# A hybrid decoder layer in fp32: raw gate and up weights with an early freed first half and two homes for the second, and another order around the first and the last weights

## The chip, the cores and the metric

The kernel runs on one core of a Trainium2 chip. The metric is the device time of one execution in microseconds; a profiled execution has its own time and a span from its first to its last instruction. TensorE multiplies matrices into PSUM, VectorE and ScalarE work element by element, GpSimd does the same from SBUF to SBUF here, and SP (SyncE) issues most DMAs. Line numbers such as L1109 are those of the kernel before.

## The reference, cut to what matters

One inference step of a decoder layer on 1024 prompt tokens and 8 x 4 sample tokens of width 1024, all in fp32: a SwiGLU FFN with half a step, a mixer (latent attention beside a convolution module), cross attention into memory tokens, a second such FFN, and a final norm. The change touches the two FFNs:

```python
def swiglu_ffn(x, g, w_gate, w_up, w_down):
    h = rmsnorm(x, g)
    return (jax.nn.silu(h @ w_gate) * (h @ w_up)) @ w_down
...
xp = xp + 0.5 * swiglu_ffn(xp, ffn1_norm[l], ffn1_w_gate[l], ffn1_w_up[l], ffn1_w_down[l])
xs = xs + 0.5 * swiglu_ffn(xs, ffn1_norm[l], ffn1_w_gate[l], ffn1_w_up[l], ffn1_w_down[l])
```

`w_gate` and `w_up` are 1024 x 2816, `w_down` is 2816 x 1024, and prompt and sample tokens are one plane of T = 1056 columns.

## The kernel before

Every fp32 operand of a matmul is split into an upper half (`w_hi`, `right_hi`, `g_hi`: the value rounded to fp32r) and a lower half (`w_lo`, ...: the rest), and `product` (L368) issues three matmuls: upper by upper (L372), lower right by upper left (L375), upper right by lower left (L376).

An FFN has 22 rows (`FF_ROWS`): row r = 2j is the gate of a pair of 128-wide chunks, row 2j + 1 the up of the same pair. A row is multiplied by Strassen's scheme in the form of Winograd: 7 steps (`STEPS`) of 24 matmuls of 264 columns instead of 8 blocks. The left operands come from the raw weights of the row, which lie in `w_raw` in two halves: a11 and a21 in the first (contraction planes 0 to 3), a12 and a22 in the second (planes 4 to 7). Steps 0, 2 and 6 take a11, a12 and a22 themselves. Steps 1, 4, 3 and 5 take sums that GpSimd makes (`make` in `left_sides`, L1105): S1 = a21 + a22, S2 = S1 - a11, a12 - S2, and a11 - a21. S2 is kept in `s2_keep`. For each step ScalarE then makes the upper half (`left_highs`, L1097) and GpSimd the lower one (`low`, L1109); "low 1" below is the lower half of step 1. TensorE's step p waits for low p. The halves of a step lie in one of four homes, 0 1 2 3 0 1 2 (`HOMES`), so step 5 uses the home of step 1; `left_free` (L1072) is the wait for the step that used a home last. For step 1 of a row that is step 5 of the row before:

```python
elif r:
    eng.wait_ge(*self.steps_done(r - 1, (4, 5, 6, 3)[p]))
```

The order on each engine is written out by hand, with semaphores. GpSimd goes through a row in the order S1, low 0, S2, low 1, low 2, a12 - S2, low 3, low 4, a11 - a21, low 5, low 6. SP loads the first half of the next row when low 5 is done and the second when low 6 is (`unit` in `loads`, L939), and between a gate row's loads and the up row's it stores the pair of chunks before (`store`, L956), which waits for VectorE's last multiplication of that pair. ScalarE copies the PSUM banks of steps 0 and 1 into the quarters of `gate_row` or `up_row` (L1174, L1179). VectorE adds the other steps to them (`add`, L1248: eight additions a row, the seventh of two quarters in SBUF, the others with PSUM), multiplies each half row by the norm's factors (`scaled`, L1266 for gate, L1268 for up) and an up row also by the silu of the gate (L1271). The first half row can be multiplied after step 4, the second after step 6.

Around the rows: the tokens are turned on TensorE and copied into `x_res` by ScalarE and VectorE (L2252, L2565); the right operands' sums and halves (T1 to T4, `right_hi`, `right_lo`) are made by VectorE and ScalarE while the first row begins; SP issues the first gate weights after all tokens. Behind the rows, the g chunks come back from HBM in pieces (`piece`), ScalarE makes `g_hi` (L1189), VectorE `g_lo` (L1276), and the down products begin with the six chunks of group 0.

## Time and profile before

| what | value |
|---|---|
| three runs | 2762.13, 2763.75, 2767.27 us, median 2763.75 |
| profiled execution | 2761.08 us, its span 2759.3 us |
| granted TensorE clock, mean | 0.969 of full speed |
| TensorE busy | 2541.6 us, 92% of the span |
| VectorE busy | 1402.6 us, 51% |
| ScalarE busy | 833.1 us, 30% |
| GpSimd busy | 1163.4 us, 42% |
| rows of FFN 1 and 2 | some 50 to 468 and 1946 to 2468 us |

Busy time is the union of an engine's instructions; a matmul's record of 0.28 us overlaps the next, which starts 0.12 us later. A row of a view gives the start and the duration of an instruction, and in brackets how long its engine was idle before it and what ended that, as the profiler infers it.

### The profile page before, as it was taken

Reading aid. Unit: us, or ns where it says so; the run is one execution under the profiler, and the core shown is the slowest. Engines: PE = TensorE matmul, PEld = TensorE weight load, DVE = VectorE, ACT = ScalarE, POOL = GpSimd, SP = SyncE. Lnnn points to the kernel's source line nnn. Section 1 sums busy time; section 2 is a strip of 40 time slices with the busy share of each in tenths; the row PEclk is TensorE's granted clock in tenths of the full one; section 3 lists DMA queues with packets and bytes.
Section 4 is the critical chain, followed back from the end, with each engine's and each line's share of the span. In section 5 each row is a group of like instructions: output and inputs, shape, how many; then the busy total and the mean of one; then the engine's idle time right before and its main releaser. Section 6 shows DMA issues by size and latency. Waiting matters only on the chain.

```text
span 2759.3 us, 44292 instructions
## 1 busy us (share of the span) xinstructions
PE 2541.6 (92%) x18006; PEld 2367.6 (86%) x18006; DVE 1402.6 (51%) x1826; ACT 833.1 (30%) x1555; POOL 1163.4 (42%) x756
## 2 busy tenths in 40 slices
PE   4899999989999988999999999999889998989998
PEld 4898888889999966887677899889789898979998
DVE  7644444443364236885863572344844444463336
ACT  5332323220021023554543330241533233330104
POOL 3566666645443323001120232002466666664452
PEclk7899999999999988999999999999999999999999
DMA  2112121242213112103453411331021212141312
GB/s 88 62 62 77 62 77 61 77 142 86 90 46 126 45 36 61 50 1 139 183 223 126 162 39 38 137 139 46 16 78 61 77 62 77 62 158 49 134 43 82
DMA packets 170933, 233.16 MB, mean 85 GB/s; under 512 B 9768, under 2 KB 148105, under 8 KB 165174
## 3 DMA queue, kind: packets, MB, share of 16 engines
q1 hardware_dynamic: 164657, 191.01, 21.3%
q0 software_dynamic: 3584, 37.75, 3.5%
q10 hardware_dynamic: 2573, 2.82, 0.3%
q8 instruction: 74, 1.21, 0.2%
q14 instruction: 45, 0.37, 0.0%
HBM read 191.45 MB, written 36.31 MB: 83 GB/s over the span
## 4 chain that ended last, share of the span: by engine, by line
PE 39%; POOL 10%; ACT 5%; DMA 4%; DVE 3%; issue 3%; ACTq 0%; SPq 0%; POOLq 0%; DVEq 0%
PE ps L372 6%; PE ps L376 6%; PE ps L375 6%; POOL w_lo L1109 6%; POOL w_lo L1105 2%; PE ps L1826 2%; PE ps L1852 2%; DMA w_raw<-in_ffn_w_up 2%; PE ps L1892 2%; DMA w_raw<-in_ffn_w_gate 2%; POOL s_keep L1105 2%; ACT w_hi L1097 1%; PE ps L1838 1%; PE ps L1946 1%; PE ps L2018 1%
## 5 line engine op out<-in xcount | busy, mean ns | idle before, releaser
L372 PE MATMUL ps<-right_hi,w_hi 128*128 128x264 f32 x2464 | 717.9, 291 | 117.2 <-POOL w_lo L1109 114.9
L376 PE MATMUL ps<-right_hi,w_lo 128*128 128x264 f32 x2464 | 705.9, 286 | 0.0
L375 PE MATMUL ps<-right_lo,w_hi 128*128 128x264 f32 x2464 | 705.8, 286 | 0.0
L372 PEld LDWEIGHTS ps<-right_hi,w_hi 128*128 128x128 f32 x2464 | 468.5, 190 | 137.4 <-issue 43.3
L375 PEld LDWEIGHTS ps<-right_lo,w_hi 128*128 128x128 f32 x2464 | 470.3, 191 | 0.2
L376 PEld LDWEIGHTS ps<-right_hi,w_lo 128*128 128x128 f32 x2464 | 469.9, 191 | 0.0
L1615 POOL CAST w_hi<-w_raw 128x1024 fp32r<-128x1024 f32 x104 | 111.6, 1073 | 768.8 <-PE ps L372 534.1
L372 PE MATMUL ps<-g_hi,w_hi 128*128 128x352 f32 x1056 | 346.3, 328 | 19.3 <-DVE g_lo L1276 11.3
L376 PE MATMUL ps<-g_hi,w_lo 128*128 128x352 f32 x1056 | 343.4, 325 | 0.0
L375 PE MATMUL ps<-g_lo,w_hi 128*128 128x352 f32 x1056 | 342.9, 325 | 0.0
L1617 POOL TENSOR_TENSOR w_lo<-w_raw,w_hi 128x1024 fp32r<-128x1024 f32 x104 | 283.9, 2730 | 8.3
L1323 DVE SCALAR_TENSOR_TENSOR x_res<-ps,x_res 128x352 f32<-128x352 f32 x192 | 99.2, 522 | 283.6 <-PE ps L376 282.0
L372 PE MATMUL ps<-h_hi,w_hi 128*128 128x352 f32 x720 | 235.6, 327 | 5.8 <-issue 4.7
L1097 ACT ACTIVATE w_hi<-w_lo 128x512 fp32r<-128x512 f32 x132 | 83.4, 631 | 517.3 <-POOL w_lo L1105 517.3
L1248 DVE TENSOR_TENSOR up_row<-up_row,ps 128x528 f32<-128x528 f32 x154 | 104.2, 700 | 259.0 <-ACT up_row L1179 164.8
L1248 DVE TENSOR_TENSOR gate_row<-gate_row,ps 128x528 f32<-128x528 f32 x154 | 104.2, 701 | 257.0 <-ACT gate_row L1179 136.6
L375 PE MATMUL ps<-h_lo,w_hi 128*128 128x352 f32 x720 | 234.2, 325 | 0.0
L376 PE MATMUL ps<-h_hi,w_lo 128*128 128x352 f32 x720 | 233.9, 325 | 0.0
L1105 POOL TENSOR_TENSOR w_lo<-w_raw 128x512 f32<-128x512 f32 x88 | 121.7, 1383 | 244.3 <-DMA w_raw<-in_ffn_w_gate 129.5
L1109 POOL TENSOR_TENSOR w_lo<-w_lo,w_hi 128x512 fp32r<-128x512 f32 x132 | 190.8, 1446 | 75.5 <-ACT w_hi L1097 72.0
L372 PEld LDWEIGHTS ps<-g_hi,w_hi 128*128 128x128 f32 x1056 | 200.6, 190 | 23.6 <-DVE g_lo L1276 14.6
L376 PEld LDWEIGHTS ps<-g_hi,w_lo 128*128 128x128 f32 x1056 | 200.9, 190 | 0.0
(329 smaller groups left out, 4613.0 us busy)
## 6 DMA issues: line engine op xcount, KB each, us to landing
g_keep<-up_row SPq DMA_DIRECT2D x22, 1056.0 KB, 4.0
g<-g_keep SPq DMA_DIRECT2D x44, 528.0 KB, 4.6
w_raw<-in_ffn_w_gate SPq DMA_DIRECT2D x44, 512.0 KB, 4.0
w_raw<-in_ffn_w_up SPq DMA_DIRECT2D x44, 512.0 KB, 4.4
w_raw<-in_ffn_w_down SPq DMA_DIRECT2D x32, 384.0 KB, 3.5
w_raw<-in_ffn_w_down SPq DMA_DIRECT2D x32, 320.0 KB, 3.1
ring<-in_cache_mem_k SPq DMA_DIRECT2D x16, 512.0 KB, 4.1
ring<-in_cache_mem_v SPq DMA_DIRECT2D x16, 512.0 KB, 5.1
```

The source lines that it names most:

```text
L372: mm = pe.matmul(out, w_hi[:, slot, c0:c0 + m], hi, start=start, stop=False)
L375: pe.matmul(out, w_hi[:, slot, c0:c0 + m], lo, start=False, stop=False)
L376: return pe.matmul(out, w_lo[:, slot, c0:c0 + m], hi, start=False, stop=stop)
L1097: act.activation(left(w_hi, p), src, ACT.Copy).then_inc(self.left_hi, 1)
L1105: pool.tensor_tensor(out, x, y, op).then_inc(self.left_made, 1)
L1109: ins = pool.tensor_tensor(left(w_lo, p), src, left(w_hi, p).bitcast(F32), ALU.subtract)
L1248: dve.tensor_tensor(out, out, other, ALU.subtract if n == 0 else ALU.add).then_inc(self.ev_done, 1)
L1323: dve.scalar_tensor_tensor(out=x, in0=ps[:, NTT * (k % 2) + tt, 0:TT], scalar=0.5, in1=x, op0=ALU.mult, op1=ALU.add).then_inc(self.x_ready, 1)
L1615: pool.tensor_copy(w_hi[:, s, :], w_raw[:, s, :]).then_inc(w_hi_done, 1)
L1617: pool.tensor_tensor(w_lo[:, s, :], w_raw[:, s, :], w_hi[:, s, :].bitcast(F32), ALU.subtract).then_inc(w_split, 1)
L1826: mm = pe.matmul(out[:, c0:c1], q_all[:, h, t * P:(t + 1) * P], k_all[:, h, c0:c1], start=True, stop=True)
L1852: mm = pe.matmul(ps[:, 6 + half % 2, (h % 4) * (V_DIM + 1):(h % 4 + 1) * (V_DIM + 1)], pt_t[:, i % 2, b * P:(b + 1) * P], v_all[:, kb, h, ...
```

## The change

`left_sides` makes the sum a11 - a21 straight behind S2, in a tile of its own (`s3_keep`), in place of making it after low 4 in the home of step 5; it is now the third sum, and a12 - S2 the fourth. The first half of `w_raw` is thereby free after the third sum and low 0, and SP loads the next row's first half then. The second half has a second home, `w_raw3`, for up rows from row 3 on; its load waits for the row that used that home last, for the half before it to have landed, and in row 3 for the roots of the norm. In the token loop SP issues the first gate weights of FFN 1 behind token 4, and ScalarE makes the left upper halves 0 and 1 behind token 6, 2 and 3 behind token 7. In the first row of both FFNs the left upper halves come in another order among the right ones. At the end of the rows ScalarE makes all six `g_hi` of group 0 ahead of the silus, and VectorE makes their `g_lo` ahead of the last row's multiplications.

```diff
@@ -229,7 +229,9 @@
         w_lo32 = at("w_lo32", [P, 2, 1024], lo_off)
         tmp_ffn = rest + 14 * RIGHT
         up_row = at("up_row", [P, 2, T], tmp_ffn)
+        w_raw3 = at("w_raw3", [P, 1024], tmp_ffn + 36 * TT)
         s2_keep = at("s2_keep", [P, KC // 2, P], tmp_ffn + 48 * TT)
+        s3_keep = at("s3_keep", [P, KC // 2, P], tmp_ffn + 48 * TT + 2048)
         x_in = at("x_in", [P, 2, D_MODEL], h_end)
         vrows = at("vrows", [N_G, P], h_end + 8192)
         cwrows = at("cwrows", [CONV_WIDTH, CONV_DIM], h_end + 8192 + 512)
@@ -876,8 +878,12 @@
             c0 = 512 * HOMES[p]
             return buf[:, c0 // 1024, c0 % 1024:c0 % 1024 + 512].rearrange("p (k f) -> p k f", f=P)
 
-        def raws():
-            a1, a2 = (w_raw[:, s, :].rearrange("p (k f) -> p k f", f=2 * P) for s in range(2))
+        def raw_home(half, third):
+
+            return w_raw3[:, :] if half and third else w_raw[:, half, :]
+
+        def raws(r):
+            a1, a2 = (raw_home(half, r % 2 and r > 1).rearrange("p (k f) -> p k f", f=2 * P) for half in range(2))
             return a1[:, :, 0:P], a2[:, :, 0:P], a1[:, :, P:], a2[:, :, P:]
 
         class FFN:
@@ -933,7 +939,7 @@
                 g = max(i for i in range(FF_LAST + 1) if FF_STARTS[i] <= c)
                 return PIECES.index((g, (c - FF_STARTS[g]) // 2 * 2))
 
-            def loads(self, sp, first):
+            def loads(self, sp, first, parts=(True, True)):
                 def unit(n, slot, dst, src):
                     sp.wait_ge(w_split, n - 1)
                     sp.dma_start(dst, src).then_inc(w_landed[slot], 16)
@@ -941,15 +947,27 @@
                 wgr = self.wg.rearrange("(k p) f -> p k f", p=P)
                 wur = self.wu.rearrange("(k p) f -> p k f", p=P)
                 wdr = self.wd.rearrange("(c p) m -> p c m", p=P)
-                dst = [w_raw[:, s, :].rearrange("p (k f) -> p k f", f=2 * P) for s in range(2)]
 
                 def row(j, s):
+                    third = s == 1 and not (isinstance(j, int) and j == 0)
+                    r = 2 * j + s
+                    rows = self.r0 + r
+                    opening = isinstance(r, int) and r == 0
                     for half in range(2):
+                        if opening and not first:
+                            sp.wait_ge(w_split, self.u0 + half - 1)
+                        elif not opening and half == 0:
+                            sp.wait_ge(self.left_made, 4 * (rows - 1) + 3)
+                            sp.wait_ge(self.left_lo, 5 * (rows - 1) + 1)
+                        elif not opening:
+                            sp.wait_ge(w_landed[1], 16 * (self.u0 // 2 + r))
+                            if isinstance(r, int) and r == 3:
+                                sp.wait_ge(self.norm.s_rt, self.norm.ot + NTT)
+                            else:
+                                before = r - 1 if isinstance(r, int) and r < 3 else r - 2
+                                sp.wait_ge(w_split, self.u0 + 2 * before + 2)
                         src = (wgr, wur)[s][:, HQ * half:HQ * (half + 1), bass.ds(2 * P * j, 2 * P)]
-                        if isinstance(j, int) and first and j == 0 and s == 0:
-                            sp.dma_start(dst[half], src).then_inc(w_landed[half], 16)
-                        else:
-                            unit(self.u0 + 4 * j + 2 * s + half, half, dst[half], src)
+                        sp.dma_start(raw_home(half, third).rearrange("p (k f) -> p k f", f=2 * P), src).then_inc(w_landed[half], 16)
 
                 def store(j):
                     sp.wait_ge(*self.muls(j + 1))
@@ -970,9 +988,15 @@
                     u = self.ud + KC * g + m
                     unit(u, u % 2, w_raw[:, u % 2, 0:n * P].rearrange("p (c f) -> p c f", c=n), wdr[:, c0:c0 + n, m * P:(m + 1) * P])
 
-                row(0, 0)
+                if parts[0]:
+                    row(0, 0)
+                if not parts[1]:
+                    return
                 row(0, 1)
-                with sp.Fori(1, FF_PAIRS) as j:
+                row(1, 0)
+                store(0)
+                row(1, 1)
+                with sp.Fori(2, FF_PAIRS) as j:
                     row(j, 0)
                     store(j - 1)
                     row(j, 1)
@@ -1082,7 +1106,7 @@
                 eng.wait_ge(w_landed[half], 16 * (self.u0 // 2 + r + 1))
 
             def left_highs(self, act, r, ps_of):
-                a11, a12, a21, a22 = raws()
+                a11, a12, a21, a22 = raws(r)
                 made = 4 * (self.r0 + r)
                 for p in ps_of:
                     if p in (0, 2, 6):
@@ -1090,14 +1114,14 @@
                         self.left_free(act, r, p)
                         src = {0: a11, 2: a12, 6: a22}[p]
                     else:
-                        act.wait_ge(self.left_made, made + {1: 1, 4: 2, 3: 3, 5: 4}[p])
-                        src = s2_keep[:, :, :] if p == 4 else left(w_lo32, p)
-                    if p == 4:
+                        act.wait_ge(self.left_made, made + {1: 1, 4: 2, 5: 3, 3: 4}[p])
+                        src = {4: s2_keep, 5: s3_keep}[p][:, :, :] if p >= 4 else left(w_lo32, p)
+                    if p in (4, 5):
                         self.left_free(act, r, p)
                     act.activation(left(w_hi, p), src, ACT.Copy).then_inc(self.left_hi, 1)
 
             def left_sides(self, pool, r):
-                a11, a12, a21, a22 = raws()
+                a11, a12, a21, a22 = raws(r)
                 rows = self.r0 + r
                 made = 4 * rows
 
@@ -1120,19 +1144,18 @@
                 pool.wait_ge(self.left_made, made + 1)
                 if rows:
                     pool.wait_ge(self.left_lo, 5 * rows)
+                    pool.wait_ge(w_split, self.u0 + 2 * r)
                 make(s2_keep[:, :, :], left(w_lo32, 1), a11, ALU.subtract)
+                make(s3_keep[:, :, :], a11, a21, ALU.subtract)
                 pool.wait_ge(self.left_made, made + 2)
                 low(1, left(w_lo32, 1))
                 low(2, a12)
                 self.left_free(pool, r, 3)
                 make(left(w_lo32, 3), a12, s2_keep[:, :, :], ALU.subtract)
-                pool.wait_ge(self.left_made, made + 3)
+                pool.wait_ge(self.left_made, made + 4)
                 low(3, left(w_lo32, 3))
                 low(4, s2_keep[:, :, :])
-                self.left_free(pool, r, 5)
-                make(left(w_lo32, 5), a11, a21, ALU.subtract)
-                pool.wait_ge(self.left_made, made + 4)
-                low(5, left(w_lo32, 5))
+                low(5, s3_keep[:, :, :])
                 low(6, a22)
 
             def pool(self, pool, split, skipped):
@@ -1192,16 +1215,17 @@
                     for k in range(HQ):
                         norm.keep_half(act, k)
                     norm.each(norm.high_of, act, B22)
-                    self.left_highs(act, 0, (0, 1))
                     norm.each(norm.high_of, act, T1)
+                else:
+                    self.left_highs(act, 0, (2, 3))
                 norm.each(norm.high_of, act, T2)
-                self.left_highs(act, 0, (2, 3))
+                self.left_highs(act, 0, (4,))
                 norm.each(norm.high_of, act, T3)
                 first_copies(0)
-                self.left_highs(act, 0, (4,))
+                self.left_highs(act, 0, (5,))
                 last_copy(0)
                 norm.each(norm.high_of, act, T4)
-                self.left_highs(act, 0, (5, 6))
+                self.left_highs(act, 0, (6,))
                 if self.nth == 0:
                     norm.first_squares(act, 2)
                 self.left_highs(act, 1, range(4))
@@ -1212,13 +1236,13 @@
                     last_copy(r)
                     self.left_highs(act, r, (5, 6))
                     if r == FF_ROWS - 1:
-                        g_high(0)
-                        g_high(1)
+                        for c in range(FF_GROUPS[0]):
+                            g_high(c)
                     if r % 2:
                         silus(r // 2)
                     if r < FF_ROWS - 1:
                         self.left_highs(act, r + 1, range(4))
-                for c in range(2, FF_CHUNKS):
+                for c in range(FF_GROUPS[0], FF_CHUNKS):
                     g_high(c)
 
                 for k in range(KC):
@@ -1304,14 +1328,17 @@
                         g_low(0)
                         g_low(1)
                     adds(r, (3, 4))
-                    scaled(r, 0)
-                    adds(r, (5, 6, 7))
                     if last:
                         g_low(2)
                         g_low(3)
+                    else:
+                        scaled(r, 0)
+                    adds(r, (5, 6, 7))
+                    if last:
+                        g_low(4)
+                        g_low(5)
+                        scaled(r, 0)
                     scaled(r, 1)
-                g_low(4)
-                g_low(5)
 
                 for g, (c0, n) in enumerate(zip(FF_STARTS, FF_GROUPS)):
                     def down_add(k, tt):
@@ -1469,6 +1496,8 @@
                     sp.wait_ge(*turned(i - 2, 1))
                 src = a["x_prompt"][0, c0:c0 + w, :] if i < QT else a["x_sample"].rearrange("b t d -> (b t) d")
                 sp.dma_start(x_in[0:w, i % 2, :], src).then_inc(x_landed[i % 2], 16)
+                if i == HALF_TOK:
+                    ffn1.loads(sp, True, (True, False))
                 if i == 1:
                     for g, name, n in ((G_FFN1, "ffn1_norm", 8), (G_MIX, "mix_norm", 8), (G_CROSS, "cross_norm", 8),
                                        (G_MEM, "mem_norm", 8), (G_FFN2, "ffn2_norm", 8), (G_Q, "q_norm", 3),
@@ -1477,7 +1506,7 @@
                         sp.dma_start(vrows[g:g + n, :], a[name].rearrange("a (k p) -> (a k) p", p=P)).then_inc(gains_in_d, 16)
                     sp.dma_start(vrows[G_FINAL:G_FINAL + 8, :], a["final_norm"].rearrange("(k p) -> k p", p=P)).then_inc(gains_in_d, 16)
                     sp.dma_start(cwrows[:, :], a["conv_w"][0]).then_inc(gains_in_d, 16)
-            ffn1.loads(sp, True)
+            ffn1.loads(sp, True, (False, True))
             for n in range(HALF_PAGES):
                 sp.dma_start(pages[n * ROWS:(n + 1) * ROWS, :],
                              a["page_table"].rearrange("b (d n) -> n (b d)", n=HALF_PAGES)[n:n + 1, :]
@@ -2263,6 +2292,10 @@
                     act.wait_ge(gains_in, 2)
                     ffn1_n.each(ffn1_n.high_of, act, B11)
                     ffn1_n.each(ffn1_n.high_of, act, B21)
+                if i == QT - 2:
+                    ffn1.left_highs(act, 0, (0, 1))
+                if i == QT - 1:
+                    ffn1.left_highs(act, 0, (2, 3))
             act.wait_ge(eps_in, 1)
             ffn1.act(act)
```

## Rows read from the trace of the kernel before

**Rows 1.** The core's span in us and its mean granted TensorE clock.

```profile
core 0: 2759.3 us, clock 0.969
```

**Rows 2.** The page's costliest groups: busy us, mean ns | idle us before, and releaser.

```profile
L372 PE MATMUL ps<-right_hi,w_hi 128*128 128x264 f32 x2464 | 717.9, 291 | 117.2 <-POOL w_lo L1109 114.9
```

**Rows 3.** GpSimd in order of time, gate row to up row: start, us, instruction.

```profile
363.21 1.61 POOL L1105 TENSOR_TENSOR w_lo<-w_raw 128x512 f32<-128x512 f32 x1 [4.86 <-DMA w_raw<-in_ffn_w_up]
364.79 1.26 POOL L1109 TENSOR_TENSOR w_lo<-w_raw,w_hi 128x512 fp32r<-128x512 f32 x1
366.02 2.30 POOL L1105 TENSOR_TENSOR s_keep<-w_lo,w_raw 128x512 f32<-128x512 f32 x1
368.40 1.28 POOL L1109 TENSOR_TENSOR w_lo<-w_lo,w_hi 128x512 fp32r<-128x512 f32 x1
```

**Rows 4.** VectorE in order of time, the same stretch.

```profile
362.22 0.70 DVE L1248 TENSOR_TENSOR gate_row<-gate_row,ps 128x528 f32<-128x528 f32 x1 [0.31 <-PE ps L376]
362.96 0.71 DVE L1248 TENSOR_TENSOR gate_row<-gate_row 128x528 f32<-128x528 f32 x1
365.14 0.70 DVE L1248 TENSOR_TENSOR gate_row<-gate_row,ps 128x528 f32<-128x528 f32 x1 [1.47 <-PE ps L376]
365.88 1.29 DVE L1266 TENSOR_TENSOR gate_row<-gate_row,rs_ffn 128x1056 f32<-128x1056 f32 x1
```

**Rows 5.** GpSimd in order of time, up row to gate row.

```profile
385.80 1.29 POOL L1105 TENSOR_TENSOR w_lo<-w_raw 128x512 f32<-128x512 f32 x1 [4.97 <-DMA w_raw<-in_ffn_w_gate]
387.05 1.74 POOL L1109 TENSOR_TENSOR w_lo<-w_raw,w_hi 128x512 fp32r<-128x512 f32 x1
388.75 2.30 POOL L1105 TENSOR_TENSOR s_keep<-w_lo,w_raw 128x512 f32<-128x512 f32 x1
391.13 2.16 POOL L1109 TENSOR_TENSOR w_lo<-w_lo,w_hi 128x512 fp32r<-128x512 f32 x1
```

**Rows 6.** VectorE in order of time, the same stretch.

```profile
381.78 1.32 DVE L1248 TENSOR_TENSOR up_row<-up_row,ps 128x528 f32<-128x528 f32 x2 [2.21 <-PE ps L376]
...
384.43 1.26 DVE L1271 TENSOR_TENSOR up_row<-up_row,gate_row 128x1056 f32<-128x1056 f32 x1
...
386.34 1.32 DVE L1248 TENSOR_TENSOR up_row<-up_row 128x528 f32<-128x528 f32 x1
...
388.50 1.40 DVE L1268 TENSOR_TENSOR up_row<-up_row,rs_ffn 128x1056 f32<-128x1056 f32 x1
389.94 2.23 DVE L1271 TENSOR_TENSOR up_row<-up_row,gate_row 128x1056 f32<-128x1056 f32 x1
```

**Rows 7.** TensorE in order of time: the first matmul of step 1 in both rows.

```profile
369.81 0.38 PE L372 MATMUL ps<-right_hi,w_hi 128*128 128x264 f32 x1 [0.44 <-POOL w_lo L1109]
...
393.41 0.38 PE L372 MATMUL ps<-right_hi,w_hi 128*128 128x264 f32 x1 [1.30 <-POOL w_lo L1109]
```

**Rows 8.** TensorE in order of time: first and last of six longer stops.

```profile
80.81 0.39 PE L372 MATMUL ps<-right_hi,w_hi 128*128 128x264 f32 x1 [2.20 <-POOL w_lo L1109]
...
2470.71 0.66 PE L372 MATMUL ps<-g_hi,w_hi 128*128 128x352 f32 x1 [2.34 <-POOL w_lo L1617]
```

**Rows 9.** Stretches: length, busy us of PE, PEld, DVE, ACT, POOL, granted clock, DMA.

```profile
81.31:84.41 3.10, 3.10 (x17) 3.10 (x16) 2.20 (x3) 0.00 (x0) 3.02 (x3) 0.52 0.00 0
...
136.00:139.60 3.60, 3.60 (x19) 3.60 (x18) 0.04 (x1) 0.00 (x0) 3.52 (x3) 0.53 0.00 0
```

**Rows 10.** VectorE in order of time, behind the last row of FFN 2.

```profile
2471.95 5.04 DVE L1276 TENSOR_TENSOR g_lo<-g,g_hi 128x1056 fp32r<-128x1056 f32 x2
2476.91 1.24 DVE L1268 TENSOR_TENSOR up_row<-up_row,rs_ffn 128x1056 f32<-128x1056 f32 x1
...
2479.36 2.42 DVE L1276 TENSOR_TENSOR g_lo<-g,g_hi 128x1056 fp32r<-128x1056 f32 x2
```

**Rows 11.** GpSimd in order of time, in the first row of both FFNs.

```profile
43.38 6.89 POOL L1109 TENSOR_TENSOR w_lo<-w_raw,w_hi 128x512 fp32r<-128x512 f32 x1 [11.55 <-ACT w_hi L1097]
...
1961.07 3.56 POOL L1109 TENSOR_TENSOR w_lo<-s_keep,w_hi 128x512 fp32r<-128x512 f32 x1 [3.34 <-ACT w_hi L1097]
```

## The prediction

> **What bounds the kernel now.** I read the span and clock first [rows 1]: 2759.3 us, TensorE's granted clock 0.969, one core. The profiled execution took 2761.08 us in all, 1.8 us more than its span and 2.67 us (0.1%) under the median of the three runs, 2763.75. I make the sum against 2761.08 and call "no change" what stays within 0.2% (5.5 us) of it, about what this measurement can tell from nothing.
>
> Next the costliest groups [rows 2]. The first of three products of a row's steps stands for 718 us of overlapping busy time; before it TensorE was idle for 117 us, 115 of them ended by GpSimd's lower halves (L1109). That is all that TensorE loses in the 44 rows of the two FFNs, and the place where the change works. So I go into one row change of each kind in the time order of GpSimd, VectorE and TensorE: gate to up [rows 3, 4] and up to gate [rows 5, 6], with the starts of step 1 [rows 7].
>
> What the reader is to see: GpSimd's first sum of a row (S1 = a21+a22) is put down to the DMA of the weights, after 4.86 and 4.97 us of idleness. But S1 also writes the home that step 5 of the row before still reads, and waits for that step by hand. VectorE's fourth addition starts when step 5 ends and its last when step 6 does: 362.22 and 365.14, so a step is 2.92 us and step 5 (call its end E) was over at 362.18; S1 began at 363.21, only 1.03 us later. At the up row step 4 was over at 381.74 [rows 6], so E was 384.66, and S1 began at 385.80, 1.14 us later. Nearly all of the 5 us of waiting is covered by a wait that stays.
>
> And a second thing: S2 lasts 2.30 us where its like last 1.28. At 366.02 it stood behind VectorE's multiplication, which reads two SBUF tensors and ended at 367.17; S2 ended 1.15 later. In the up row they alternate: S1 ends 387.09, the addition of two quarters (386.34) ends 0.57 later, low 0 1.13 after that, the multiplication 1.11 after that, S2 1.15, the next multiplication 1.12, low 1 1.12, at 393.29 [rows 5, 6]. One of the two engines works at a time. The Trainium skill states the rule for it (SBUF — State Buffer, "SBUF: two separate sides"): a VectorE operation with two SBUF inputs and a GpSimd operation hold a shared port pair exclusively for a whole instruction. The traces agree, within 0.2 us per instruction.
>
> **The change part by part.** *Loads.* The first half is freed after S1, low 0, S2 and the new third sum X = a11-a21; the second half has two homes from row 3 on. X is over at about E+6.6 and the next S1 is due about 23 us after the last, so a load takes some 5 us (the idleness above), so both halves are down long before it. SP's new waits hold up only what is behind them in its queue, the second half and the store of g; the store in turn waits for multiplications that are over while step 1 runs (389.94 and 2.23 us, [rows 6]), and the up row's loads behind it still have some 15 us. The wait for the DMA is gone, and what is late next is step 5. S1 starts 0.12 us after E instead of 1.03 or 1.14, at the boundaries from rows 2 to 21: 10 of gate to up and 9 of up to gate in each FFN. Rows 1 and 2 still wait for the whole row before.
>
> *The third sum.* X was made behind step 4's half, hidden; now it stands between S2 and low 1, and step 1 waits for low 1: 0.44 us of idleness ended by it after the gate row, 1.30 after the up row [rows 7]. X is not covered by anything. TensorE's next E is 14.85 us after the start of step 1 (369.81 to 384.66), so what low 1 loses, the row loses.
>
> I run both boundaries again from E with the increments just read (a GpSimd instruction held up ends 1.13 to 1.15 after its holder, back to back 1.24, the quarter addition 0.57, a multiplication 1.11).
> Gate to up: S1 0.12 to 1.40; quarter addition, due at 0.78, 1.97; low 0 3.10; S2 4.34; the multiplication, due at 3.70, 5.45; X 6.58; low 1 7.82. Before: 369.68-362.18 = 7.50. Loss 0.32.
> Up to gate: VectorE's earlier multiplication holds S1 until 385.69, that is 1.03; S1 2.18; quarter addition 2.75; low 0 3.88; multiplication 4.99; S2 6.14; multiplication 7.26; X 8.39; low 1 9.63. Before: 393.29-384.66 = 8.63. Loss 1.00: nearly the whole of X, as the multiplication leaves S1 a gain of only 0.2.
> Rows: 20 x 0.32 + 18 x 1.00 = +24.4 us. Bounds: X at 2.30, as S2 is, adds 1.15 each (+44); X hidden entirely would put low 1 at 6.58 and 8.39, which is -23 (20 x 0.92 and 18 x 0.24).
>
> *The clock.* TensorE starts step 0 0.15 us after low 0 and is through after 3.17 (388.94 to 393.41 less 1.30). The idleness before step 1 becomes 7.95-3.25-3.17 = 1.5 us after gate rows and 9.76-4.03-3.17 = 2.5 after up rows. Six idle stretches of 2.2 us or more begin at full clock in the FFNs, from 2.20 us at 80.81 to 2.34 at 2470.71 [rows 8]; after five of them the granted clock fell to its lower level, 1.2 GHz. A fall costs 3.10 us at 0.52 (1.49 lost) after the first, 3.60 us at 0.53 (1.69 lost) after another stop, at 135 [rows 9]; 1.6 is taken. At the 1.3 us of today the clock stays at full. I take 14 falls after the 18 up rows and 3 after the 20 gate rows: 17 x 1.6 = +27 us. Bounds: none, and 18 with half of the gate rows (+45).
>
> *Order at the end of the rows.* All six upper halves of g come ahead of the silus, and VectorE makes g's lower halves ahead of its four last multiplications. Before, g_lo 4 and 5 (2479.36) stood behind 2.4 us and more of multiplications, and those behind a 5.04 us pair of halves that shared the port with GpSimd [rows 10], and TensorE's first down block needs both. The multiplications move behind; the same port pair takes some back: -4.5 an FFN, -9 in all. Bounds 0 and -6 each. The last store and the down weights behind it come some 2 us later, under TensorE's first two down units (54 products of 352 columns each; by a step's 24 of 264 in 2.92 us an estimate of 8.8 us a unit); without that cover they would cost those 2 us.
>
> *First rows.* In FFN1 the gate weights are loaded ahead of token 5 and the left halves 0 to 3 are made while tokens are still turned. The 1 MB delays the tokens behind it by less than the 5 us of a load, under ScalarE's first eight right halves; without them the delay would show. But ScalarE now waits inside the token loop for the fourth sum, five GpSimd instructions (S2, X, low 1, low 2, the sum) of 1.24 us behind low 0, before it copies the last token: about 6 us later, with everything that VectorE makes from that. In return GpSimd's low 0 no longer stands 6.89 us behind VectorE's run [rows 11] and VectorE's chain runs with less company. -1.5 net, bounds +6 and -5. In FFN2 ScalarE makes halves 2 to 4 earlier; low 4, which lasted 3.56 us behind VectorE [rows 11], is issued some 3 us sooner, and steps 4 to 6 follow it: -3, bounds +2 and -6. There the new order has ScalarE wait for the fourth sum ahead of the second right sums' upper halves, with the next steps' copies queued behind; that is the +2.
>
> **Sum:** 24.4 + 27 - 9 - 4.5 = +38; 2761.1 + 38 = 2799 us.
>
> **Rivals.** *No falls of the clock:* the gaps of 2.5 us lie so that the clock holds, as after the sixth of the six. 24.4 - 13.5 = +11, 2772 us. Against it five of six; for it that one, and that these gaps are at the short end.
> *GpSimd keeps the port (the other side):* S2, X and low 1 follow one another with no wait between S2 and X, and VectorE's multiplication does not get in before low 1 is done. Then low 1 ends at 6.82 after gate rows (-0.68) and 8.62 after up rows (0), the gaps stay at 1.5 us or less and the clock with them: -13.6 - 13.5 = -27, 2734 us. It decides from the point where the multiplication waits for three GpSimd instructions in place of one. For it: VectorE held GpSimd off through eight instructions for 5.6 us at 43.38 [rows 11]. Against it: a multiplication issued during low 0 got in ahead of S2, which had been issued before it [rows 5, 6].
> *The change does nothing to the rows:* S1 is held by something else and X falls into the same time. Then only ends and starts count, -13.5, 2748; hardly possible, since X must end before low 1 begins on the same engine.
>
> **How the numbers follow.** Falls of the clock (2783 to 2822): 0.52. No falls (2764 to 2783): 0.22. The port kept, or larger gains at the ends (under 2756): 0.18. A cancelling of all within 0.2%: 0.08. The forecast is the first: 2799, its own range 2783 to 2822. The range for 8 in 10 takes in the second and fourth cases and the upper part of the third: 2745 to 2822; about 0.11 lies under it and 0.07 over it (all up rows and half of the gate rows with falls, the starts at their worst, 2836). Faster by over 0.2%: 0.20. Within: 0.10; slower: 0.70, the first case and most of the second.
>
> **What the changed profile would show.** GpSimd's waits for the gate and up weights gone from row 3 on. S1 starting 0.1 us after VectorE's fourth addition could, and at 1 us behind a multiplication in up rows. X and S2 before low 1, one of them 2.2 us or more. TensorE's idleness before step 1 at 2.5 and 1.5 us; the clock at 0.5 for some 3 us after up rows; a pair of rows at 47.4 us at full clock and 49 with a fall, where it was 46.1 (E 362.18, 384.66 and 393.41 + 14.85). I am wrong if low 1 ends less than 7.5 us after E in gate rows, if the clock holds after gaps of 2.5 us, or if either FFN starts its row 2 more than 6 us apart from now.

## The result, and the profile after

The changed kernel takes 2786.10 us (median of 4 runs, 2783.22 to 2790.39) where the kernel before takes 2764.21 (4 runs): a ratio of 1.0080, 95% interval 1.0062 to 1.0097. It is slower by 0.8%. The forecast was 2799 us, in a range from 2745 to 2822. It was made as a change of +38 us from the profiled execution before; by the medians the change is 21.9 us. The profiled execution of the changed kernel took 2783.22 us and stands 22.1 us above the one before [rows 1] in its span:

```profile
core 0: 2781.4 us, clock 0.970
```

One correction to the table ahead of the prediction: the rows of FFN 1 ran to about 574 us in the trace before, not to 468; no step of the prediction used that figure.

The line of the page that answers [rows 2], the first product of a row's steps. Its last columns are TensorE's idle time ahead of it and what ended it:

```profile
L374 PE MATMUL ps<-right_hi,w_hi 128*128 128x264 f32 x2464 | 723.8, 294 | 139.8 <-POOL w_lo L1133 121.9
```

TensorE now stops for 139.8 us where it stopped for 117.2, and GpSimd's lower halves (now L1133) still end most of it. The view of waits for GpSimd, from 120 to 560 us of the changed kernel (us in total, times, longest):

```profile
POOL w_lo L1129 <- PE ps L378: 111.9, 18, 6.8
POOL w_lo L1133 <- ACT w_hi L1121: 29.6, 41, 0.8
```

No DMA is left in it. The change did what it says: the weights are there. But S1 (`w_lo` L1129) still waits some 6 us, now openly for the product of step 5, and begins 0.18 us behind it after a gate row (370.94; step 5 is over at 370.76, by VectorE's fourth addition below), where it was 1.03 us. GpSimd in order of time over both changes of row, up to gate first ([rows 5] and [rows 3] of before):

```profile
346.35 2.00 POOL L1129 TENSOR_TENSOR w_lo<-w_raw 128x512 f32<-128x512 f32 x1 [6.09 <-PE ps L378]
348.31 1.73 POOL L1133 TENSOR_TENSOR w_lo<-w_raw,w_hi 128x512 fp32r<-128x512 f32 x1
350.02 2.30 POOL L1129 TENSOR_TENSOR s_keep<-w_lo,w_raw 128x512 f32<-128x512 f32 x1
352.28 2.27 POOL L1129 TENSOR_TENSOR s_keep<-w_raw 128x512 f32<-128x512 f32 x1
354.51 1.26 POOL L1133 TENSOR_TENSOR w_lo<-w_lo,w_hi 128x512 fp32r<-128x512 f32 x1
...
370.94 1.29 POOL L1129 TENSOR_TENSOR w_lo<-w_raw,w_raw 128x512 f32<-128x512 f32 x1 [6.10 <-PE ps L378]
372.18 1.75 POOL L1133 TENSOR_TENSOR w_lo<-w_raw,w_hi 128x512 fp32r<-128x512 f32 x1
373.89 1.28 POOL L1129 TENSOR_TENSOR s_keep<-w_lo,w_raw 128x512 f32<-128x512 f32 x1
375.13 2.29 POOL L1129 TENSOR_TENSOR s_keep<-w_raw 128x512 f32<-128x512 f32 x1
377.39 1.25 POOL L1133 TENSOR_TENSOR w_lo<-w_lo,w_hi 128x512 fp32r<-128x512 f32 x1
```

In each group the lines are S1, low 0, S2, X and low 1. VectorE in the same stretch, the multiplications and the fourth addition of the gate row (370.80):

```profile
345.94 1.26 DVE L1295 TENSOR_TENSOR up_row<-up_row,gate_row 128x1056 f32<-128x1056 f32 x1
...
349.87 1.30 DVE L1292 TENSOR_TENSOR up_row<-up_row,rs_ffn 128x1056 f32<-128x1056 f32 x1
351.20 2.23 DVE L1295 TENSOR_TENSOR up_row<-up_row,gate_row 128x1056 f32<-128x1056 f32 x1
...
370.80 0.70 DVE L1272 TENSOR_TENSOR gate_row<-gate_row,ps 128x528 f32<-128x528 f32 x1 [0.31 <-PE ps L378]
...
374.45 1.83 DVE L1290 TENSOR_TENSOR gate_row<-gate_row,rs_ffn 128x1056 f32<-128x1056 f32 x1
```

X lasts 2.29 us in the second group, since the multiplication that ended at 376.28 went in ahead of it; X ended 1.14 later. In the first group S2 and X are both held so. Low 1 is over at 355.77 and 378.64, and TensorE starts step 1 0.13 us later each time. TensorE in order of time, from one up row's step 0 (277.80) over the gate row behind it to the next and the one after (first matmuls of step 0 or 1 alone):

```profile
277.80 0.38 PE L374 MATMUL ps<-right_hi,w_hi 128*128 128x264 f32 x1 [0.38 <-POOL w_lo L1133]
...
307.10 0.58 PE L374 MATMUL ps<-right_hi,w_hi 128*128 128x264 f32 x1 [2.53 <-POOL w_lo L1133]
326.60 0.38 PE L374 MATMUL ps<-right_hi,w_hi 128*128 128x264 f32 x1 [0.39 <-POOL w_lo L1133]
331.31 0.38 PE L374 MATMUL ps<-right_hi,w_hi 128*128 128x264 f32 x1 [1.54 <-POOL w_lo L1133]
...
350.19 0.39 PE L374 MATMUL ps<-right_hi,w_hi 128*128 128x264 f32 x1 [1.10 <-POOL w_lo L1133]
355.90 0.38 PE L374 MATMUL ps<-right_hi,w_hi 128*128 128x264 f32 x1 [2.52 <-POOL w_lo L1133]
374.06 0.38 PE L374 MATMUL ps<-right_hi,w_hi 128*128 128x264 f32 x1 [0.39 <-POOL w_lo L1133]
```

The stops before step 1 are 1.54 us after gate rows and 2.53 after up rows, where they were 0.44 and 1.30 [rows 7]. As S1 begins sooner, those before step 0 are shorter, 0.39 and 1.10 us, where the trace before has:

```profile
366.18 0.39 PE L372 MATMUL ps<-right_hi,w_hi 128*128 128x264 f32 x1 [1.08 <-POOL w_lo L1109]
...
388.94 0.39 PE L372 MATMUL ps<-right_hi,w_hi 128*128 128x264 f32 x1 [1.35 <-POOL w_lo L1109]
```

So the two changes of row in a pair lose some 1.4 us together, not the 2.3 that step 1 shows. A pair of rows takes 374.06 - 326.60 = 47.46 us, and 326.60 - 277.80 = 48.80 when the clock falls within it. The stretches behind the stops at 307.10 and 355.90 (length, busy us of PE, PEld, DVE, ACT, POOL, granted clock, DMA) show that of two equal stops one is followed by a fall:

```profile
307.10:310.40 3.30, 3.30 (x16) 3.30 (x17) 0.00 (x0) 0.93 (x2) 2.50 (x3) 0.54 0.95 272
355.90:359.20 3.30, 3.30 (x27) 3.30 (x28) 0.00 (x0) 0.91 (x2) 2.49 (x3) 1.00 0.95 275
```

I took the granted clock of the 7 us behind each of the 20 stops of 2.50 to 2.54 us: 0.76 to 0.79 in seven of them, 1.00 in thirteen. All 20 stops of 1.53 or 1.54 us, behind gate rows, had 1.00.

Where the 22.1 us came from, by comparing the first matmul of a step in both traces: FFN 1's row 2 begins 1.84 us sooner (112.03 to 110.19), its row 21 14.75 later (550.49 to 565.24), so its rows lost 16.6. FFN 2 begins 10.4 later, its row 2 8.87 and its row 21 26.67 later: the end of FFN 1, with all that lies between the FFNs, gave back some 4.4, FFN 2's start 1.5, and its rows lost 17.8. The span's end is 22.1 later: FFN 2's end gave back 4.6. Rows +34.4, starts -3.3, ends -9.

### The profile page after: what moved, and what is told of

Same layout as the page of the kernel before. It is cut to its first block, busy times and chain, and to the rows that moved or that the text cites. A ratio compares the mean times of both kernels' runs of the same rounds, so it can differ in the third digit from the quotient of the medians.

```text
span 2781.4 us, 44347 instructions
## 1 busy us (share of the span) xinstructions
PE 2544.9 (91%) x18006; PEld 2374.9 (85%) x18006; DVE 1405.7 (51%) x1826; ACT 837.2 (30%) x1555; POOL 1172.0 (42%) x756
## 4 chain that ended last, share of the span: by engine, by line
PE 48%; POOL 5%; DVE 3%; issue 3%; ACT 2%; DMA 1%; ACTq 0%; SPq 0%; POOLq 0%; DVEq 0%
PE ps L374 10%; PE ps L378 10%; PE ps L377 10%; POOL s_keep L1129 3%; PE ps L1855 2%; PE ps L1881 2%; PE ps L1921 2%; POOL w_lo L1133 2%; PE ps L1867 1%; PE ps L1975 1%; PE ps L2047 1%; PE ps L2182 1%; PE ps L2045 1%; PE ps L1937 1%; PE ps L2162 1%
## 5 line engine op out<-in xcount | busy, mean ns | idle before, releaser
L374 PE MATMUL ps<-right_hi,w_hi 128*128 128x264 f32 x2464 | 723.8, 294 | 139.8 <-POOL w_lo L1133 121.9
L1121 ACT ACTIVATE w_hi<-w_lo 128x512 fp32r<-128x512 f32 x88 | 55.6, 632 | 495.8 <-POOL w_lo L1129 495.8
L1133 POOL TENSOR_TENSOR w_lo<-w_raw,w_hi 128x512 fp32r<-128x512 f32 x132 | 190.3, 1442 | 31.7 <-ACT w_hi L1121 31.7
L377 PEld LDWEIGHTS ps<-g_lo,w_hi 128*128 128x128 f32 x1056 | 199.5, 189 | 0.0
```

Of the source, the lines that this page charges most:

```text
L374: mm = pe.matmul(out, w_hi[:, slot, c0:c0 + m], hi, start=start, stop=False)
L377: pe.matmul(out, w_hi[:, slot, c0:c0 + m], lo, start=False, stop=False)
L1133: ins = pool.tensor_tensor(left(w_lo, p), src, left(w_hi, p).bitcast(F32), ALU.subtract)
```

## The experiments

### The third sum behind low 1

```diff
-                make(s3_keep[:, :, :], a11, a21, ALU.subtract)
                 pool.wait_ge(self.left_made, made + 2)
                 low(1, left(w_lo32, 1))
+                make(s3_keep[:, :, :], a11, a21, ALU.subtract)
```

> The changed kernel with the third sum X made behind low 1 in place of ahead of it; all else as changed. Theory A (X stands on the path to step 1, and GpSimd and VectorE take turns at one port): low 1 ends 1.13 to 1.24 us earlier at each of 38 boundaries, so a pair of rows takes 45.1 us in place of 47.46, the stops before step 1 are 1.3 and 0.4 us, no fall of the clock behind them; 2783 - 45 - 8 = 2730 us, 1.2% under before. Rival B (a row costs the sum of what GpSimd does from the end of step 5 on, whatever the order; the loss comes from the new loads): same work, same loads, 2783 us within 5.

Measured: 2724.46 us (4 runs), ratio to the kernel before 0.9864 (0.9846 to 0.9882). One line moved, and 0.8% slower becomes 1.4% faster. GpSimd in order of time, S1, low 0, S2, low 1 and X:

```profile
355.73 1.29 POOL L1129 TENSOR_TENSOR w_lo<-w_raw,w_raw 128x512 f32<-128x512 f32 x1 [4.88 <-PE ps L378]
356.98 1.75 POOL L1133 TENSOR_TENSOR w_lo<-w_raw,w_hi 128x512 fp32r<-128x512 f32 x1
358.69 1.28 POOL L1129 TENSOR_TENSOR s_keep<-w_lo,w_raw 128x512 f32<-128x512 f32 x1
360.05 2.18 POOL L1133 TENSOR_TENSOR w_lo<-w_lo,w_hi 128x512 fp32r<-128x512 f32 x1
362.18 1.28 POOL L1129 TENSOR_TENSOR s_keep<-w_raw 128x512 f32<-128x512 f32 x1
```

Step 1 follows low 1 at 362.35 with 0.32 us of idleness, and 1.30 after up rows; a pair is 45.02 us, and the clock is at 1.00 in the rows of both FFNs (112 to 560 and 1991 to 2440 us). So X's place ahead of low 1 costs 2.4 us a pair, 49 in 20 pairs, and the falls.

### The third sum twice

```diff
+                pool.tensor_tensor(s3_keep[:, :, :], a11, a21, ALU.subtract).then_inc(FFN.s3_first, 1)
+                pool.wait_ge(FFN.s3_first, rows + 1)
                 make(s3_keep[:, :, :], a11, a21, ALU.subtract)
```

> The changed kernel with X made twice in the same place, the second over the first. A: one more instruction of 1.24 to 1.28 us and a wait of 0.1 between S2 and low 1, on the path at 38 boundaries: +50 us, stops before step 1 of 3.9 and 2.9 us, and the clock falls after most of them (some 30 falls of 1.3 to 1.6 us, in place of 6): 2783 + 50 + 35 = 2868 us; without more falls 2833. B: GpSimd has 6 us to spare in each row, 2783 within 5.

Measured: 2899.92 us (one run), 32 above theory A's 2868. TensorE's first matmuls of step 1, then the stretches behind two of them in the same trace:

```profile
200.61 0.58 PE L374 MATMUL ps<-right_hi,w_hi 128*128 128x264 f32 x1 [2.88 <-POOL w_lo L1134]
...
229.31 0.39 PE L374 MATMUL ps<-right_hi,w_hi 128*128 128x264 f32 x1 [3.86 <-POOL w_lo L1134]
```

```profile
229.31:232.61 3.30, 3.30 (x20) 3.30 (x21) 0.00 (x0) 0.93 (x2) 2.50 (x3) 0.71 0.96 309
232.61:235.91 3.30, 3.30 (x23) 3.30 (x23) 0.70 (x1) 2.74 (x6) 2.63 (x3) 0.77 0.03 8
```

The stops are 2.88 and 3.86 us, 1.34 more each, so 20 pairs lose 53 us. Most of the other 64 us above the changed kernel is the clock: behind each of the 20 stops of FFN 1 the granted clock of the next 7 us lies between 0.56 and 0.79, also where the first matmul is still at full speed (0.39 us) and the clock falls a little later. That is 7 x 0.22 = 1.5 us for most stops and 3.1 for the three at 0.56. The sum is on the path, one for one; the expectation had too few falls.

### The order at the end of the rows alone

The kernel before with the edits to `g_high`, `g_low` and `scaled` in the last row, and nothing else of the change.

> The kernel before with the other order of upper and lower halves of g behind the last row alone. A: the four multiplications leave the path of the first down block, -4.5 us in each FFN, 2761 - 9 = 2752 us, 0.3% under before. Rival: what TensorE gains at the start of the down products it loses to later loads (the last store and the down weights behind it), 2761 within 2.

Measured: 2750.04 us (5 runs), ratio 0.9960 (0.9946 to 0.9973), 11 us less. VectorE in order of time, behind the last row of FFN 2 ([rows 10] of before):

```profile
2461.93 4.80 DVE L1276 TENSOR_TENSOR g_lo<-g,g_hi 128x1056 fp32r<-128x1056 f32 x2
2466.65 1.25 DVE L1268 TENSOR_TENSOR up_row<-up_row,rs_ffn 128x1056 f32<-128x1056 f32 x1
```

The last two lower halves of g are over at 2466.73, ahead of the four multiplications. The good part of the change is real, and it is hidden in the total under the lost rows.

### Short multiplications

The changed kernel, with `scaled`'s multiplications over 8 columns in place of 1056.

> The changed kernel with VectorE's multiplications by the norm's factors and by the silu cut to 8 of 1056 columns, so that the FFN's outputs lack them; order and waits as changed. A (the port is shared): S2 and X fall to 1.25 us, low 1 ends 6.9 us after step 5 at every boundary in place of 8.0 and 9.6, a pair of rows takes 43.8 us: 2783 - 70 - 8 = 2705 us. Rival C (S2 and X last 2.3 us by themselves, by where their tiles lie): their length stays, a pair stays at 47.4 us, 2783 less a few us.

Measured: 2690.01 us (one run), 93 less than the changed kernel's profiled execution and 15 under theory A's 2705. GpSimd, S2 and X:

```profile
349.42 1.29 POOL L1129 TENSOR_TENSOR s_keep<-w_lo,w_raw 128x512 f32<-128x512 f32 x1
350.67 1.29 POOL L1129 TENSOR_TENSOR s_keep<-w_raw 128x512 f32<-128x512 f32 x1
```

S2 and X fall from 2.30 and 2.27 us to 1.29 each, with GpSimd's own work unchanged. The stops before step 1 are 0.52 and 0.54 us, a pair is 43.8. Held-up instructions wait for VectorE's, and without those they last their own 1.29 us. The Trainium skill (SBUF — State Buffer, "SBUF: two separate sides") states that a VectorE operation with two SBUF inputs and a GpSimd one exclude each other from a shared port pair for a whole instruction; this run agrees.

### Old loads, and the first sum apart

Three kernels that tell apart what bounds S1. In the first, the run with X behind low 1 gets the loads of the kernel before (one home a half, freed by low 5 and low 6).

> The run with the third sum behind low 1, with the loads of the kernel before: one home for each half of the weights, the first half freed when low 5 is done, the second when low 6 is. Theory A (the early freed half and the second home buy nothing, as low 5 is issued early enough that the weights land before step 5 of the row before ends): 2724 us as before, within 3 us, and the stop of GpSimd's first sum still put down to TensorE. Rival B (the wait for the DMA comes back in place of the one for step 5): about 1 us more in each of some 40 rows, 2760 us.

Measured: 2723.93 us (4 runs), ratio 0.9874 (0.9858 to 0.9891), where the new loads had 2724.46. GpSimd's waits, 120 to 560 us:

```profile
POOL w_lo L1117 <- PE ps L378: 38.8, 8, 4.9
POOL w_lo L1117 <- DMA w_raw<-in_ffn_w_gate: 30.4, 6, 5.3
...
POOL w_lo L1117 <- DMA w_raw<-in_ffn_w_up: 24.5, 5, 5.0
```

S1 waits 4.9 us on average in the 19 cases, and the profile puts the end of it down to step 5 or to the DMA, whichever came last; theory A's total is right, but it had step 5 as the releaser of all. The early freed half and the second home, the core of the change, are worth nothing here that these runs can tell. The early X has its part in that. SP's issues of an up row's weights in the kernel before, and in this one:

```profile
357.13 1.62 SPq L939 DMA_DIRECT2D w_raw<-in_ffn_w_up x2
```

```profile
302.93 1.62 SPq L945 DMA_DIRECT2D w_raw<-in_ffn_w_up x2
```

Before, that was 5.05 us ahead of the end of step 5 (362.18), and S1 began 6.08 us after the issue [rows 3]. Here low 5 no longer stands behind X, the issue is 5.90 us ahead of the end of step 5 (308.83, by VectorE), and S1 begins at 309.01, again 6.08 us after the issue: the old loads come just in time.

In the second, S1 gets the tile of its own and X goes back behind low 4, with the new loads:

```diff
-                make(left(w_lo32, 1), a21, a22, ALU.add)
-                low(0, a11)
+                make(s1_keep[:, :, :], a21, a22, ALU.add)
                 pool.wait_ge(self.left_made, made + 1)
...
-                make(s2_keep[:, :, :], left(w_lo32, 1), a11, ALU.subtract)
-                make(s3_keep[:, :, :], a11, a21, ALU.subtract)
-                pool.wait_ge(self.left_made, made + 2)
-                low(1, left(w_lo32, 1))
+                make(s2_keep[:, :, :], s1_keep[:, :, :], a11, ALU.subtract)
+                low(0, a11)
+                low(1, s1_keep[:, :, :])
```

> The changed kernel, with S1 in place of a11 - a21 in the tile of its own, and a11 - a21 back behind low 4, in the home of step 5. S1 and S2 then wait for no product, and after step 5 of the row before only ScalarE's upper half of step 1 and low 1 are left; the first half of the weights is freed one sum later, the second half keeps its two homes. Theory A (each row is bounded by step 5 and the GpSimd instructions behind it): low 1 is over some 3 us after step 5, ahead of TensorE's step 1, the stops before steps 0 and 1 go, a row is seven steps of 2.92 = 20.4 us, a pair 41 where the changed kernel has 47.5; 40 rows x 3.3 less and the 8 us of slow clock less: about 2645 us. Rival B (GpSimd, with eleven operations of 1.3 to 2.2 us a row, is the next bound): the stops move to another step, a pair is 43 to 44 us, 2690 to 2710. If S1 was not held by step 5 at all: 2724 or more, as in the run with the third sum behind low 1.

Measured: 2698.66 us (4 runs), ratio 0.9772 (0.9756 to 0.9789): below the 2724 of a kernel in which step 5 doesn't matter, above theory A's 2645, within rival B's range but not for its reason, as the last run below shows. GpSimd's waits, the same stretch:

```profile
POOL s_keep L1129 <- DMA w_raw<-in_ffn_w_gate: 21.4, 9, 2.7
POOL s_keep L1129 <- DMA w_raw<-in_ffn_w_up: 20.6, 10, 2.4
```

S1 waits for the DMA again, 2.2 us each time, behind a load that the late X holds up (the run with X early, below, shows that); TensorE stops 0.55 to 1.29 us a row, and a pair is 43.4 us.

In the third, the same kernel has the old loads.

> The kernel with the first sum in a tile of its own, with the loads of the kernel before. Theory A: with step 5 out of the way the DMA is what S1 waits for: a load is issued at low 5 and low 6 and takes some 5 us, so S1 begins some 5 us behind low 6 and low 1 is over some 5 us later; if that is ahead of TensorE's step 1 nothing is lost (2645), if it is behind it the stop is back with a DMA as its releaser: 2 to 4 us in a row, 2730 to 2800. Rival B (the loads don't matter in any order of the sums): the same as the run with the new loads, within 5 us.

Measured: 2776.76 us (one run), 78 more than with the new loads. GpSimd's waits, one of TensorE's stops after an up row, and the 7 us behind another of the same 3.34 us, at 255.45 (the columns are those of the stretches above):

```profile
POOL s_keep L1117 <- DMA w_raw<-in_ffn_w_up: 47.5, 10, 5.0
...
POOL s_keep L1117 <- DMA w_raw<-in_ffn_w_gate: 43.6, 9, 5.5
```

```profile
302.08 0.58 PE L374 MATMUL ps<-right_hi,w_hi 128*128 128x264 f32 x1 [3.34 <-POOL w_lo L1121]
```

```profile
255.45:262.45 7.00, 7.00 (x57) 7.00 (x58) 0.97 (x1) 2.34 (x5) 5.92 (x4) 1.00 0.38 154
```

So the loads are worth nothing with S1 in step 5's home and X behind low 1, and 78 us with S1 out of that home and X behind low 4. Two things differ between these pairs of runs, S1's tile and X's place, and no run takes them apart. Part of the 78 us is the clock, 0.96 in the rows of both FFNs (113 to 558 and 2015 to 2490 us) where it was 0.99 and 1.00.

### Low 0 ahead of S1, and the early third sum behind low 1

Two ways to take the rest of the stop from the kernel with S1 apart. The first puts `low(0, a11)` ahead of S1 and S2.

> The kernel with the first sum in a tile of its own, with low 0 ahead of S1 and S2 instead of behind them. There S1 waited 2.4 to 2.7 us for the DMA of the weights and low 0 stood behind S1 and S2: TensorE stopped 0.5 to 1.3 us before step 0 of each row. Theory A (low 0 needs only the first half, and step 0 is what stops): low 0 is over some 3 us sooner, low 1 ends when it did, about when step 1 is due; the stop before step 0 goes, 0 to 0.3 us is left before step 1: a pair 41 to 41.5 us where it was 43.4, 2650 to 2660 us. Rival B (the wait for the DMA is of both halves and everything behind it shifts, so that low 1 is late now): the stop moves to step 1 and keeps more than half of its size, 2675 to 2700.

Measured: 2702.31 us (4 runs), ratio 0.9782 (0.9764 to 0.9799), as without it. It is rival B, 2 us above its range: the DMA now ends low 0's wait (GpSimd still waits for both halves ahead of it), and the stop reappears before step 1, up to 1.43 us; a pair is 43.2 us.

The second makes X behind low 1, in the tile that S1 has left:

```diff
                 low(1, s1_keep[:, :, :])
+                pool.wait_ge(self.left_lo, 5 * rows + 2)
+                make(s1_keep[:, :, :], a11, a21, ALU.subtract)
...
-                self.left_free(pool, r, 5)
-                make(left(w_lo32, 5), a11, a21, ALU.subtract)
-                pool.wait_ge(self.left_made, made + 4)
-                low(5, left(w_lo32, 5))
+                low(5, s1_keep[:, :, :])
```

> The kernel with the first sum in a tile of its own, with a11 - a21 made behind low 1, in the tile that S1 has left by then, so that the first half of the weights is free some 10 us sooner (after the third sum of a row, as in the changed kernel) and nothing of it is on the way to low 1. Theory A (what holds S1 there is the load, issued behind the late sum a11 - a21): the waits for the DMA go, S1 follows low 6 of the row before, TensorE has no stop of more than 0.2 us in the rows, a pair is 41 us, 2645 to 2655 us. Rival B (GpSimd's eleven instructions, held up by VectorE, are the bound by then): waits for the DMA go and stops of 0.5 us or more stay behind low 0 or low 1, a pair 42 to 43.4 us, 2665 to 2700.

Measured: 2649.75 us (4 runs, 2642.80 to 2652.58), ratio 0.9597 (0.9580 to 0.9614): 4.0% faster than the kernel before, and by the two ratios 4.8% faster than the changed one. Its group of the page, as in [rows 2]:

```profile
L374 PE MATMUL ps<-right_hi,w_hi 128*128 128x264 f32 x2464 | 711.0, 289 | 32.3 <-POOL w_lo L1133 16.6
```

Of 121.9 us that GpSimd's lower halves held TensorE, 16.6 are left. From 116 to 520 us no stop of over 0.1 us stands in TensorE's rows, and from one X of an up row to the next (314.79 to 355.67) a pair is 40.88 us: fourteen steps of 2.92. It is theory A, but for waits for the DMA of up to 1.1 us that stay before S1 and cost TensorE nothing.

### One long stop

The changed kernel with X made 15 times in row 4 of FFN 1 alone, to shift what follows.

> The changed kernel with the third sum made 15 times in place of once in one row alone, row 4 of FFN 1. It shifts all later rows by one delay D of some 18 to 28 us and leaves every later stop as long as it was (2.5 us before step 1 of the even rows). In the changed kernel the granted clock fell after the stops of rows 2, 10 and 18 of either FFN and after no other of the same length. Theory P (which of the equal stops is followed by a fall depends on where in time it lies): later falls of FFN 1 come in other rows than 10 and 18, again some four pairs apart, and the total is that of the changed kernel, 2783, plus D within 3 us. Rival Q (it depends on the row, or on something in the kernel that repeats with the rows): falls in rows 10 and 18 as before. Rival R (the earlier stops of a row decide with it): rows next to the long stop alone differ.

Measured: 2809.84 us (one run). The expectation misread one thing: in the changed kernel the falls lie after the stops of rows 2, 10 and 18 in FFN 1, but of rows 2, 4, 12 and 20 in FFN 2. TensorE at the stops of rows 4, 10 and 14 of FFN 1:

```profile
184.60 0.59 PE L374 MATMUL ps<-right_hi,w_hi 128*128 128x264 f32 x1 [21.29 <-POOL w_lo L1134]
...
330.62 0.39 PE L374 MATMUL ps<-right_hi,w_hi 128*128 128x264 f32 x1 [2.53 <-POOL w_lo L1134]
...
425.55 0.58 PE L374 MATMUL ps<-right_hi,w_hi 128*128 128x264 f32 x1 [2.53 <-POOL w_lo L1134]
```

By the granted clock of 7 us behind each stop, FFN 1's falls are now in rows 2, 4, 6 and 14; rows 10 and 18 have 1.00. Theory P in this: which of the equal stops is followed by a fall changes when they lie elsewhere in time, and is tied neither to their length nor to their row. Each kernel has one trace, so a change from one execution to the next isn't ruled out: a stop of 2.85 us in the first row (78.71) was followed by 0.56 in the changed kernel, and the same stop here (78.59, 2.83 us), ahead of the edit, by 1.00. Theory P's total, the delay within 3 us, missed: it is 26.6 us above, 18.8 of it the longer stop; 22.2 is reached by row 20, and some 3.5 more come between the FFNs, which I can't explain from one run.

## Why the prediction was right in sign and 13 us too high

**What bounds S1** was right: the wait for the DMA covered the wait for step 5's home, which stays. With X behind low 1, S1 begins 0.2 us behind step 5 with the old loads as with the new, and the run with S1 in a tile of its own shows that the home, and not something else, was what held it.

**X on the path** was right in place and size. The forecast had stops of 1.5 and 2.5 us and a pair of 47.4 at full clock; they are 1.54, 2.53 and 47.46. Seen in one row, the turns at the port came as worked out: one multiplication between S2 and X after gate rows; one ahead of S2 and one ahead of X after up rows. Low 1 ends 7.88 and 9.60 us behind step 5, where 7.82 and 9.63 were said. The rival in which GpSimd keeps the port didn't happen; nor did the one in which the rows don't change.

**The clock** is the step that failed, as a term of the sum that was mis-sized and that accounts for the 16 us between +38 and +22: 17 falls of 1.6 us, +27. The size of one was about right (1.34 us by the two pairs, 1.5 by the clock over 7 us), the count was not: 7 after 20 up rows, none after 20 gate rows, so about +10, in the one execution that has a trace. The prediction's own sign of being wrong, a clock that holds after gaps of 2.5 us, came true in thirteen of 20. That the time still fell into the case with falls, at its lower end (2783), owes something to luck: the case was meant for some 17 of them. I had taken five falls in six stops of 2.2 us or more [rows 8] as a rule for equal stops; six single stops were too few, and none of them was one of a row of equal stops. The doubled sum shows that falls after every stop do occur, but at 2.88 and 3.86 us. The worst case that the prediction gives, 2836, comes to some 2829 by its own terms (24.4 + 45 - 9 + 8).

**The ends** were right: -9 forecast, 9 in the trace, 11 by the run with that edit alone. **The starts** gave 3.3 in place of 4.5: FFN 1 -1.84 where -1.5 was said, FFN 2 -1.5 where -3 was said. FFN 2's first two rows hold three falls of the clock (1975.8, 1996.3 and 2006.5 us) where the trace before has two, about the size of what is missing; no run tests that. In FFN 1 ScalarE waits in the token loop, as foreseen:

```profile
42.74 0.63 ACT L1121 ACTIVATE w_hi<-w_lo 128x512 fp32r<-128x512 f32 x1 [7.96 <-POOL w_lo L1129]
```

The measured terms make the sum: rows +34.4, of it 7 falls some 10 and the longer pairs the rest, starts -3.3, ends -9: +22.1, the difference of the spans.

## What to carry to other kernels

A wait that the profile puts down to one releaser can cover a second wait that ends just before it: before removing the first, look for the second in the code and date it from another engine's rows; the same loads were worth nothing with one arrangement of the sums and 78 us with another. An operation that is made earlier to free a buffer belongs behind the instruction that the bottleneck waits for, not ahead of it: one line here made the difference between 0.8% slower and 1.4% faster. And when several edits come in one change, time them apart: this one held a gain of 11 us at the ends, a loss of some 34 in the rows, and loads that bought nothing once X was early, and paid beside an edit it lacked.

## What the runs showed of the hardware that was not expected

Equal stops of TensorE did not have equal consequences. Of 20 stops of 2.50 to 2.54 us, seven were followed by a granted clock of 0.76 to 0.79 over the next 7 us (the lower level, 1.2 GHz, for part of it), thirteen by 1.00. In each FFN three of the falls come 191.2 us apart, four pairs (behind the stops at 115.90, 307.10 and 498.29, and at 2071.80, 2262.99 and 2454.16), and with the rows shifted the falls lay in other rows. Length alone doesn't decide it on either side of 2.5 us: a stop of 1.76 us in the trace before (135.05) was followed by a fall [rows 9], and of 14 stops of 3.34 or 3.35 us in the run with S1 apart and the old loads three were followed by 1.00. At 2.88 and 3.86 us all 20 of FFN 1 were followed by a fall, though not always at once. What decides it is left open.
